# Norm squares between the parts of x, and the second slab group's splits and taps moved forward

**Profile.** One profiled execution on the slowest core, in us unless ns is written; L12 is line 12 of the kernel. 1 busy time (PEld: TensorE's weight loads), 2 busy tenths in 40 slices (PEclk: granted clock), 3 DMA queues, 4 the chain that ended last, 5 costly groups with the idle time before them and its releaser, 6 DMA issues.

```text
span 676.3 us, 10216 instructions; the slowest of 8 cores (671.5 to 676.3 us)
## 1 busy us (share of the span) xinstructions
PE 647.1 (96%) x4060; PEld 591.6 (87%) x4060; DVE 318.1 (47%) x733; ACT 252.7 (37%) x557; POOL 9.7 (1%) x23
## 2 busy tenths in 40 slices
PE   5998799999999999999999999999999899999995
PEld 3786689898988889899999999999999689999951
DVE  3687678687686957400544444420031722333322
ACT  4472774746657463301622222210053321222221
POOL 0000000000000000000200000000010000000000
PEclk7997989999999999999999999999999989999998
DMA  8843343443626242999386666667736535799940
GB/s 210 287 123 111 113 126 85 135 119 102 191 57 188 72 147 79 275 310 339 118 244 212 191 209 192 202 203 199 205 125 200 174 125 187 255 299 280 311 165 16
DMA packets 37801, 121.42 MB, mean 180 GB/s; under 512 B 4408, under 2 KB 8698, under 8 KB 37754
## 3 DMA queue, kind: packets, MB, share of 16 engines
q1 hardware_dynamic: 33482, 116.49, 55.8%
q10 hardware_dynamic: 4272, 4.28, 2.5%
HBM read 120.43 MB, written 0.33 MB: 179 GB/s over the span
## 4 chain that ended last, share of the span: by engine, by line
PE 87%; DVE 7%; ACT 3%; DMA 1%; issue 1%; SPq 0%; DVEq 0%; ACTq 0%
PE ps L451 17%; PE ps L593 12%; PE ps L393 12%; PE ps L224 7%; PE ps L216 6%; PE ps L217 6%; PE ps L218 6%; PE ps L602 3%; PE ps L552 2%; PE ps L480 2%; DVE cacc L996 2%; PE ps L402 2%; PE ps L471 2%; PE ps L318 1%; PE ps L300 1%; DMA h<-in_x 1%
## 5 line engine op out<-in xcount | busy, mean ns | idle before, releaser
L216 PE MATMUL ps<-hs,whi 128*128 128x512 f32 x192 | 79.3, 413 | 0.2 <-DVE wlo L201 0.2
L217 PE MATMUL ps<-hs,whi 128*128 128x512 f32 x192 | 76.3, 398 | 0.0
L218 PE MATMUL ps<-hs,wlo 128*128 128x512 f32 x192 | 76.3, 397 | 0.0
L451 PE MATMUL ps<-hs,more 128*128 128x194 f32 x448 | 74.8, 328 | 0.2
L451 PEld LDWEIGHTS ps<-hs,more 128*128 128x128 f32 x448 | 73.7, 189 | 0.7 <-ACT hs L836 0.6
L224 PE MATMUL ps<-hw,raw 128*128 128x194 f32 (+1 forms) x384 | 68.4, 335 | 3.4 <-DVE xbc L987 3.4
L224 PEld LDWEIGHTS ps<-hw,raw 128*128 128x128 f32 x384 | 66.2, 194 | 4.3 <-DVE xbc L987 3.7
L996 DVE SCALAR_TENSOR_TENSOR cacc<-xbc,par,cacc 128x511 f32<-128x511 f32 (+3 forms) x96 | 64.0, 666 | 5.9 <-ACT cacc L705 3.6
L593 PE MATMUL ps<-hs,more 128*128 128x128 f32 x448 | 50.8, 275 | 1.5 <-DVE hs L1323 1.5
L593 PEld LDWEIGHTS ps<-hs,more 128*128 128x128 f32 x448 | 50.3, 192 | 1.6 <-issue 1.6
L1181 DVE SCALAR_TENSOR_TENSOR mix<-ps,par,rpost 128x194 f32<-128x194 f32 (+1 forms) x16 | 6.5, 409 | 93.2 <-ACT rpost L650 93.2
(11 more groups left out here) (218 smaller groups left out, 978.6 us busy)
## 6 DMA issues: line engine op xcount, KB each, us to landing
raw<-in_slabs SPq DMA_DIRECT2D x112, 512.0 KB, 5.2
more<-in_slabs SPq DMA_DIRECT2D x104, 512.0 KB, 5.0
csb<-cs_scratch ACTq DMA_DIRECT2D x8, 514.0 KB, 5.5
h<-in_x SPq DMA_DIRECT2D x8, 256.0 KB, 9.6
par<-in_par SPq DMA_DIRECT2D x1, 306.0 KB, 10.6
rows<-in_rows SPq DMA_DIRECT2D x1, 256.0 KB
out<-down SPq DMA_DIRECT2D x2, 128.0 KB, 2.6
wdt<-in_wdt SPq DMA_DIRECT2D x1, 128.0 KB, 4.2
```

The costliest lines, as they stand in the source:

```text
L216: pe.matmul(ps[:, bank, :], wh, k.hs[:, c, 0, :], start=(c == 0), stop=False)
L217: pe.matmul(ps[:, bank, :], wh, k.hs[:, c, 1, :], start=False, stop=False)
L218: return pe.matmul(ps[:, bank, :], wl, k.hs[:, c, 0, :], start=False, stop=(c == KT - 1))
L451: up = lambda n, c, bank: pe.matmul(ps[:, bank, 0:NU], weights(n, c), k.hs0[:, c, :], start=(c == 0), stop=(c == KT - 1))
```

**Old kernel.**

| What | us |
|---|---|
| median of 3 runs | 677.71 (677.27 to 677.78) |
| the profiled execution | 678.0 |
| its span on the slowest core (core 1) | 676.3 |
| spans of the 8 cores | 671.5 to 676.3 |
| TensorE busy in the span | 647.1 (96%) |
| VectorE busy / ScalarE busy | 318.1 (47%) / 252.7 (37%) |
| VectorE idle before the first use of `rpre` at 35.64 | 6.06 |
| ScalarE idle before the norm's root at 34.20 | 7.40 |
| ScalarE idle before `e` at 67.74, for the sums from DRAM | 5.71 |

**Reference program.**

```python
# layer 0, the part that the change touches; x is (1, 512, 1024) float32
h = rmsnorm(x, a_norm_pre)                  # x * rsqrt(mean(x*x) + eps) * w
zxbcdt = h @ in_proj                        # z 2048, xbc 4096, dt 32
xbc = silu(causal_dwconv(xbc, conv_w, conv_b))      # 4 taps per channel
dt = softplus(dt_raw + dt_bias)
a = -exp(a_log)
# ssd_scan, chunked: 8 groups of 4 heads, state 128
da_cs = cumsum(dt * a)                      # within a chunk
cb = C @ B.T ; y_diag = (cb * exp(seg(da_cs))) @ (x * dt) ; states = B.T @ (decay * x * dt)
y = y_diag + C @ states_in + d_skip * x
yg = y * silu(z) ; yg = rmsnorm per group(yg) * gate_w
h = x + rmsnorm(yg @ out_proj)
# then ConvFFN, sliding-window attention with sinks, ConvFFN, each with residual and norms
```

**Patch.** The squares of x run between the last parts of x on ScalarE and VectorE instead of behind all of them, and their sum is made in step 8. x is laid out by tile in DRAM, so each 256 KB tile is contiguous. Ten keepers follow dt's products of step 0. The high and low parts of slabs 6 and 7 are made before the norm's root. In the second group, tap 0 and the convolution of the second x tile, slab 12's high and low parts and the scaling of slab 8's product (B) stand before the exponentials (ScalarE) and the mask products (VectorE) of group 0.

```diff
-SUM_STEP = 10
+SUM_STEP = 8
-WARM = (9, 10, 4, 8, 6)
+WARM = (9, 10, 4, 8, 6, 10)
@@ sp_program
-            sp.dma_start(k.h[:, c, :], k.d_x[:, c, :]).then_inc(k.x_loaded[c], 16)
+            sp.dma_start(k.h[:, c, :], k.d_x[c, :, :]).then_inc(k.x_loaded[c], 16)
@@ pe_program, with_first_slabs
+        if step == 0:
+            keep_clock(WARM[5])
@@ act_program
+    def x_squares(c):
+        if c >= 2:
+            act.wait_ge(k.sq_added, c - 1)
+        act.activation(k.sq[c % 2][:, :], k.h[:, c, :], ACT.Square).then_inc(k.sq_done, 1)
...
-    for c in range(KT):
-        if c >= 2:
-            act.wait_ge(k.sq_added, c - 1)
-        act.activation(k.sq[c % 2][:, :], k.h[:, c, :], ACT.Square).then_inc(k.sq_done, 1)
+        if c >= 4:
+            x_squares(c - 4)
+    for c in range(KT - 4, KT):
+        x_squares(c)
+    high(1, 0)
+    high(1, 1)
@@ act_program, softplus_steps and behind it
-        high(1, 0)
...
-    high(1, 1)
@@ act_program, in_group
             tap0(1, 0)
+            tap0(1, 1)
+            high(2, 0)
             exps(0)
...
-        if g == 0:
-            tap0(1, 1)
         exps(g + 1)
-        if G + 1 < NG:
+        if g and G + 1 < NG:
             high(G + 1, 0)
@@ dve_program (add_x_squares(c) is the old loop's body: a copy for c = 0, else an add)
+        if c >= 4:
+            add_x_squares(c - 4)
+    for c in range(KT - 4, KT):
+        add_x_squares(c)
     for c in range(KT):
         dve.wait_ge(k.x_loaded[c], 16)
         dve.tensor_scalar(k.hw[:, c, :], k.h[:, c, WC0:SEQ], col(k, "a_pre", c), None, ALU.mult).then_inc(k.window_done, 1)
+    low_slab(k, dve, GROUP_SLABS)
+    low_slab(k, dve, GROUP_SLABS + 1)
...
-        low(1, 0)
...
-    low(1, 1)
@@ dve_program, in_group
             scale_xbc(1, 1)
             conv(1, 0)
+            conv(1, 1)
+            low(2, 0)
+            scale_xbc(1, 2)
         else:
             norm_y(g - 1)
         ssd_2(g)
...
         if G < NG:
-            if g == 0:
-                add_gate_squares(0)
-                low(G + 1, 0)
-            conv(G, 1)
-            scale_xbc(G, 2)
             if g:
-                add_gate_squares(g)
+                conv(G, 1)
+                scale_xbc(G, 2)
+            add_gate_squares(g)
             low(G + 1, 1)
@@ host
-            "x": padded[core * OUT:core * OUT + SEQ].T.reshape(KT, P, SEQ).transpose(1, 0, 2),
+            "x": padded[core * OUT:core * OUT + SEQ].T.reshape(KT, P, SEQ),
```

More of the change, by code:

```diff
@@ L950, in dve_program, with add_x_squares @@
     own = Steps(dve, k.dve_own)
+    def add_x_squares(c):
+        dve.wait_ge(k.sq_done, c + 1)
+        if c == 0:
+            dve.tensor_copy(k.acc[:, :], k.sq[0][:, :]).then_inc(k.sq_added, 1)
+        else:
+            dve.wait_ge(k.sq_added, c)
+            dve.tensor_tensor(k.acc[:, :], k.acc[:, :], k.sq[c % 2][:, :], ALU.add).then_inc(k.sq_added, 1)
     dve.memset(k.eps[:, :], EPS).then_inc(k.eps_set, 1)
```

**Effect.** Change in run time: -1.4%.

The changed kernel takes 0.986 of the time before, 95% interval 0.9837 to 0.9884: 9.5 us less, 677.49 us (median) to about 668.0 us, just past the fast end of the range given (668.2 to 674.5). The undisturbed executions took 667.57 and 668.46 us; in the other four (691.45 to 735.32 us), one of them the profiled one, some cores of one die ran at a lower granted clock (in the profiled one cores 2 and 3, behind the stretch that is looked at here), and times, ratios and medians, here and in the experiments, leave such executions out.

The account below looks back on a forecast made before the run. TensorE was taken to bound the kernel, waiting at the slab groups' hand-over for a serial VectorE and ScalarE chain. 2.5 + 3 + 1.5 + 0.3 = 7.3 us, less about 0.8, gives 6.5 us: 671.2 us, range 668.2 to 674.5.

Parts of the forecast that it names:

- the start: TensorE idles 5.03 us at the start and runs slow after; keepers bring up to 0.9 us forward, 0.3 us in the sum.
- the moves in the second slab group: Second group: work moved ahead of the masks' products ends slab 11's wait of 3.37 us; net about 1.5 us.
- The chain to the token columns: From the norm's sum: columns ready 4 to 5 us earlier, removing a 2.53 us wait and some 3 us of clock loss.
- ScalarE was to hold the root back: Before the root, ScalarE waits for slab 0 and casts a high part, about 1.7 us; about 2 of 3.4 us remain.
- late mask products: Group 0's products with the masks may come about a microsecond late; about 0.8 us taken off the sum.
- a new wait of about 2.5 us: Second group: third and fourth convolutions end later than slab 11, so TensorE waits about 2.5 us there, with some low clock.
- The squares, spread between the parts of x: Before the norm's sum: the squares are summed early enough for the sum at step 8; no size of its own.
- the first wait's term: At the token columns: 2.5 us of wait plus 3 us of clock loss in the sum.
- The way to a slower kernel: Moved convolutions hold up the mask products, new waits drop the clock twice more: 679.5 us; chance of slower 0.05.

**Why the prediction came out 3 us too slow.**

The prediction was 671.2 us, 6.5 us less than before; the changed kernel takes about 668.0 us, 9.5 us less. Two terms of its sum failed: the start, taken as worth 0.3 us, gave 2.03 us, and the moves in the second slab group, taken as worth 1.5 us, gave 3.21 us.

The main cause: TensorE no longer waits for VectorE at two places of the hand-over from the first to the second slab group, and its clock no longer falls behind them. The first is the wait for the token columns of dt (2.51 us in the median of the eight cores, with 1.5 to 3.1 us of lowered clock behind it), which ended a serial chain from the norm's sum. With the sum back in step 10 and the splits of slabs 6 and 7 back behind the root, the wait was 2.5 us again and the kernel took 3.9 us longer. The second is slab 11's wait of 3.37 us for the scaling that frees its bank; with the second group's moves undone it came back and the kernel took 2.8 us longer. The rest comes from the start, where the third step of the first slabs begins 2.03 us sooner. (Times without another source are medians over the eight cores of starts on TensorE.)

- The chain to the token columns was to end 4 to 5 us earlier and take away a wait of 2.5 us and about 3 us of lowered clock. Nearly so: 3.01 us up to the columns, 2.5 of them the wait, and 2.34 us behind them, 5.35 us against 5.5. The 3 us of clock had been read from core 1, and held there (9.57 us before, 6.48 after); on five of the eight cores it was 1.5 to 1.6 us. On core 1 the last VectorE step before the columns moved from 59.55 to 53.48 us, 6.1 us, of which about 2.1 are the start's, so the chain itself gave 4.0 us, the low end of the 4 to 5.
- ScalarE was to hold the root back behind slab 0 and a cast, which eats about 1.7 us of the sum's lead. Right. With the splits of slabs 6 and 7 alone put back, the root started at 28.04 us on core 4, right behind the sum, against 30.31 us; 0.52 us of that are an earlier start there (step 3 at 14.45 against 14.97 us), which leaves 1.75 us. The splits' gain and this price nearly cancel: from step 3 to group 1's product of C and B it was 64.85 against 64.89 us, and the time stayed the same (ratio 0.9854 against 0.9860).
- The start was to give 0.3 us, at most 0.9. This term was mis-sized: it gave 2.03 us. The step that failed took the low clock there as nearly free, as if the parts of x set the pace. They did not: on core 4, steps 1 and 2 took 17.37 - 12.83 = 4.5 us before and 14.97 - 11.95 = 3.0 us after. Without the keepers the clock was 0.50 from 10 to 15 us on core 4, step 1's products took 0.63 us in place of 0.39 on all eight cores, and step 3 came 1.49 us later; with x strided again, called "little" in the prediction, it came 1.12 us later. In the time they cost 0.9 and 1.2 us, within the intervals, and no run undid both, so how the 2.03 us divide between them stays open.
- The second group's moves were to give 1.5 us, less 0.8 us for late mask products. The 0.8 was right (0.90). The 1.5 was mis-sized: 2.84 + 0.37 = 3.21 us. I expected a new wait of about 2.5 us before group 1's transposes, with a lowered clock that takes back much of the gain. The wait came in two pieces, 0.87 and 0.85 us on core 1 with transposes between them, and the clock stayed at 1.00, while the old wait of 3.37 us went together with its lowered clock: on core 1 slab 11 took 2.79 us, not 5.07.
- The squares, spread between the parts of x, were to be summed early enough for step 8. They were, but no run puts them back alone. On core 1 of the kernel before their last sum on VectorE ended at 27.72 us, 5.5 us ahead of the matmul at 33.22. With that matmul 3.4 us earlier, 2.1 us would be left by this estimate, so the old order of the squares might have done as well.

The start was short by 2.03 - 0.3 = 1.7 us and the second group by 2.31 - 0.7 = 1.6 us; less 0.15 us by which the first wait's term was too large, that is the difference between the 6.5 us of the sum and the 9.7 us that the stages show. The Trainium skill's page "TensorE: Matmul & The Clock Gate", section "What's actually happening", says that the array's clock is gated by how busy TensorE has just been, and low by default. This case agrees: on core 4 the clock was 0.50 from 10 to 15 us without the keepers and 1.00 with them.

The way to a slower kernel, moved convolutions that hold up the masks and eat all that is won, did not come: they filled VectorE while ScalarE waited for the sums from DRAM, and delayed the masks by 0.90 us.

**What to carry to other kernels.**

Price a wait of TensorE together with the clock behind it: here a wait of 2.5 us was followed on some cores by full clock and on others by up to 3 us of loss. Then look at what the next wait gives back: with the sum and the splits both put back it took up 1.6 us of that loss, so only the two cores that had lost 3 us kept any of it, 1.4 us. When a serial chain on other engines ends just behind TensorE's arrival, it is enough to get it ahead: of two ways to shorten it, either alone kept the time within what can be measured, and taking both back cost 3.9 us. So parts that each seem free when undone singly may be the larger part of a gain together.

**What the runs showed that I had not expected.**

- The same wait does not always lower the clock. With the sum and the splits both put back, waits of 2.49 to 2.54 us on all eight cores of one execution were followed by full clock on three and a lowered one on five; the next stage took 6.5 us on the three and 8.0 to 9.5 us on the five. In the kernel before, waits of 2.49 to 2.53 us lowered it on all eight (8.0 to 9.6 us). With the sum alone put back, waits of 0.66 to 0.69 us lowered it on none of eight. The Trainium skill's page "TensorE: Matmul & The Clock Gate", section "What's actually happening", says that the gate's window runs freely and does not start with the kernel; cores with equal waits would then scatter, as they do here.
- A lost clock is partly given back. In that execution core 1 was 3.05 us behind core 0 at group 0's states (counted from the token columns), 2.25 us at the mask products and 1.42 us at slab 11 (77.17 - 57.47 against 76.12 - 57.84), since it no longer had to wait for the masks (0.7 us) nor for the states behind them (0.8 us). The three cores that had lost 1.6 us had given back all of it by then.
- The layout of x in DRAM, 256 KB contiguous against 2 KB rows 16 KB apart, moved the latest core's second tile from 11.35 to 10.47 us, and step 3 from 16.29 us to 15.17 (14.77 to 15.22 in the other kernels with keepers and contiguous x), though a partition's row is 2 KB in both. Why was not tried.
